# Sine products of the rotary embedding moved from VectorE to GpSimd in a two-layer hybrid trunk

## What was changed

The two sine products of each layer run on GpSimd, which starts when in4 to in7 have been taken out of PSUM (and, in the first layer, the tables are ready). VectorE leaves them out and waits for both products before its first cosine product. The cosine products, the subtraction and the addition stay on VectorE.

```diff
@@ gpsimd
-            for l in range(1, DEPTH):
-                filled(gp, l, "norm1")
-                gp.memset(words(extra2, 1024, 3072), 0.0).then_inc(ev("intra_zeroed"), 1)
+            for l in range(DEPTH):
+                if l:
+                    filled(gp, l, "norm1")
+                    gp.memset(words(extra2, 1024, 3072), 0.0).then_inc(ev("intra_zeroed"), 1)
+                else:
+                    gp.wait_ge(ev("rope_table"), 2)
+                for name in ("in4", "in5", "in6", "in7"):
+                    taken(gp, l, name)
+                for half, to in ((heads[:, :, :, 0:32], sin_x1), (heads[:, :, :, 32:64], sin_x2)):
+                    nc.gpsimd.tensor_tensor(to, half, sinT[:].unsqueeze(2).broadcast_to([P, TT, NHEADS, 32]), ALU.mult).then_inc(ev("sines"), 1)
@@ vector
                 cb = cosT[:].unsqueeze(2).broadcast_to([P, TT, NHEADS, 32])
-                sb_ = sinT[:].unsqueeze(2).broadcast_to([P, TT, NHEADS, 32])
-                V.tensor_tensor(sin_x1, x1, sb_, ALU.mult)
-                link(V.tensor_tensor(sin_x2, x2, sb_, ALU.mult))
-
                 dv.wait_ge(ev("decay"), l + 1)
                 filled(dv, l, "U0")
                 ...
+                dv.wait_ge(ev("sines"), 2 * l + 2)
                 link(V.tensor_tensor(x1, x1, cb, ALU.mult))
                 link(V.tensor_tensor(x2, x2, cb, ALU.mult))
                 V.tensor_tensor(x1, x1, sin_x2, ALU.subtract)
```

## What the kernel has to compute

```python
def rope(x, pos):
    hd = x.shape[-1]
    half = hd // 2
    inv_freq = ROPE_THETA ** (-jnp.arange(half, dtype=F32) * 2.0 / hd)
    ang = pos.astype(F32)[..., None] * inv_freq
    cos = jnp.cos(ang)[:, :, None, :]
    sin = jnp.sin(ang)[:, :, None, :]
    xf = x.astype(F32)
    x1, x2 = xf[..., :half], xf[..., half:]
    return jnp.concatenate([x1 * cos - x2 * sin, x2 * cos + x1 * sin], -1).astype(x.dtype)

def mixer_block(...):
    proj = h @ w_in
    ...
    y_a = hgrn2_mixer(a_q, a_f, a_i, a_g, lower_bound, hgrn_norm_g)
    y_b = swa_sink_mixer(rope(heads(b_q, B_HEADS), pos), rope(heads(b_k, B_KV_HEADS), pos),
                         heads(b_v, B_KV_HEADS), sinks)
    y_c = dsa_mixer(rope(heads(c_q, C_HEADS), pos), rope(heads(c_k, 1), pos)[:, :, 0], c_v,
                    rope(heads(i_q, IDX_HEADS), pos), rope(heads(i_k, 1), pos)[:, :, 0], i_w)
```

## Where the time went without the edit

| | |
|---|---|
| time, median of 3 runs | 1115.45 us (1114.68 to 1117.15) |
| profiled execution, its own time | 1117.86 us |
| span of the profiled execution | 1116.1 us |
| TensorE matmuls busy | 1018.2 us (91%) |
| VectorE busy | 505.7 us (45%) |
| ScalarE busy | 302.8 us (27%) |
| GpSimd busy | 2.7 us (0%), 10 instructions |
| HBM traffic | 332.63 MB, mean 298 GB/s |
| chain that ended last | PE 74%, DMA 18%, DVE 3%, ACT 2% |

### One profiled run, no edit

One profiled execution on the slowest core, in us unless ns is written; L12 is line 12 of the kernel. 1 busy time (PEld: TensorE's weight loads), 2 busy tenths in 40 slices (PEclk: granted clock), 3 DMA queues, 4 the chain that ended last, 5 costly groups with the idle time before them and its releaser, 6 DMA issues.

```text
span 1116.1 us, 14670 instructions
## 1 busy us (share of the span) xinstructions
PE 1018.2 (91%) x5952; PEld 689.9 (62%) x5952; DVE 505.7 (45%) x1143; ACT 302.8 (27%) x565; POOL 2.7 (0%) x10
## 2 busy tenths in 40 slices
PE   5899999999997999979979999999999989977676
PEld 3655658888786555535557555788888855533233
DVE  2134498687662434324231447865375244312224
ACT  3241221351403323223232212333331143212112
POOL 0000000000000000000000000000000000000000
PEclk9899999999998999989989999999999989989888
DMA  9881434575987779999996333555269569999993
GB/s 380 367 329 76 179 149 201 226 312 216 393 362 299 295 316 430 426 427 429 426 428 240 107 120 151 226 226 224 78 276 418 220 279 428 427 428 425 429 427 124
DMA packets 24252, 332.63 MB, mean 298 GB/s; under 512 B 2816, under 2 KB 3072, under 8 KB 4224
## 3 DMA queue, kind: packets, MB, share of 16 engines
q1 hardware_dynamic: 24192, 331.76, 72.3%
HBM read 330.70 MB, written 1.05 MB: 297 GB/s over the span
## 4 chain that ended last, share of the span: by engine, by line
PE 74%; DMA 18%; DVE 3%; ACT 2%; SPq 2%; issue 1%; another core or an unknown queue 0%; DVEq 0%
PE pair L574 16%; PE pair L630 13%; DMA extra<-in_w_down 11%; PE pair L722 8%; PE pair L892 7%; PE pair L859 4%; DMA extra<-in_w_gu 4%; PE pair L920 4%; PE pair L596 4%; PE pair L910 4%; DMA ring<-in_w_in 3%; PE pair L799 2%; PE pair L832 2%; PE pair L639 2%; SPq L481 2%; PE pair L753 1%
## 5 line engine op out<-in xcount | busy, mean ns | idle before, releaser
L574 PE MATMUL pair<-hT,ring 128*128 128x256 f32 x832 | 182.0, 380 | 0.0
L574 PEld LDWEIGHTS pair<-hT,ring 128*128 128x128 f32 x832 | 157.6, 190 | 23.5 <-issue 2.4
L630 PE MATMUL pair<-ring,hT 128*128 128x512 f32 (+1 forms) x384 | 150.9, 549 | 3.1 <-DVE gate L1322 3.1
L630 PEld LDWEIGHTS pair<-ring,hT 128*128 128x128 f32 x384 | 70.4, 190 | 73.3 <-issue 73.2
L892 PE MATMUL pair<-ring,qT 128*32 128x512 f32 x704 | 85.4, 624 | 17.0 <-DMA ring<-in_w_gu 17.0
L859 PEld LDWEIGHTS pair<-gate,hT 128*128 128x128 f32 x640 | 79.1, 202 | 19.7 <-issue 19.7
L1198 DVE SCALAR_TENSOR_TENSOR extra<-ring,cond,extra 128x512 f32<-128x512 f32 x112 | 84.2, 752 | 4.0
L859 PE MATMUL pair<-gate,hT 128*128 128x128 f32 x640 | 84.4, 288 | 1.8 <-DVE gate L1506 1.8
L892 PE MATMUL pair<-extra,qT 128*32 128x512 f32 x448 | 60.3, 671 | 19.2 <-DMA extra<-in_w_gu 19.2
L1577 DVE SCALAR_TENSOR_TENSOR xT<-pair,mod,xT 128x256 f32<-128x256 f32 x144 | 59.7, 477 | 22.9 <-PE pair L920 21.7
L920 PE MATMUL pair<-gate,bT 128*128 128x256 f32 x288 | 66.6, 384 | 0.0
(11 more groups left out here) (288 smaller groups left out, 1222.8 us busy)
## 6 DMA issues: line engine op xcount, KB each, us to landing
ring<-in_w_gu SPq DMA_DIRECT2D x38, 2048.0 KB, 24.1
extra<-in_w_gu SPq DMA_DIRECT2D x26, 2048.0 KB, 28.3
ring<-in_w_ada SPq DMA_DIRECT2D x24, 2048.0 KB, 12.0
ring<-in_w_down SPq DMA_DIRECT2D x21, 2048.0 KB, 30.8
ring<-in_w_in SPq DMA_DIRECT2D x14, 2048.0 KB, 35.5
ring<-in_w_gates SPq DMA_DIRECT2D x12, 2048.0 KB, 7.4
extra<-in_w_down SPq DMA_DIRECT2D x11, 2048.0 KB, 20.3
ring<-in_w_branch SPq DMA_DIRECT2D x6, 2048.0 KB, 7.4
```

The source lines that it names most:

```text
L574: m = mm(dst[:, j * S:(j + 1) * S], w[:, k, j * P:(j + 1) * P], rhs[:, k, :], start=k == 0, stop=k == KD - 1)
L630: m = mm(dst[:, 512 * t:512 * t + n], hT[:, k, t * P:t * P + P], w[:, k, :], start=k == 0, stop=k == KD - 1)
```

## Measured

New time over old: 0.9971, so close to no change.

The kernel with the change takes 1113.25 us (median of 10 runs, 1111.01 to 1114.98) against 1116.98 us for the kernel before on the same chips (1114.57 to 1118.45). The ratio is 0.9971, 95% interval 0.9959 to 0.9982: 3.2 us faster by the ratio, between 2.0 and 4.6 us. The ratio is not the quotient of the two medians, which lie 3.7 us apart (0.9967).

A forecast was written before the change was run, and what follows sets the result against it. TensorE was taken to set the end, held up once per layer by VectorE's late copy of U0. Winning 1.4 us per layer gave 1115.45 - 2.7 = about 1112.8 us, range 1111.0 to 1117.5.

The forecast's parts named there:

- TensorE waits about 1.5 us per layer for the copy of U0, and this can be won whole: Between U products and next matmuls: TensorE's gap behind VectorE's sine products and copy; up to 1.5 us per layer won.
- one product takes 4.1 us on GpSimd: Sine product on GpSimd: length taken as 4.1 us, between estimates of 3.3 and 5.0 us; 1.4 us won per layer.
- the same sum: Chain behind the sine products: with product length g, roping ends near 137.3 + 2g + 8.1, the weighted sums at 157.2 + 2g.
- the weighted sums behind the roping (the rotary embedding on VectorE) use up what is left, and the gain is whole up to a product of 4.05 us: VectorE's two sums end 11.8 us after roping; TensorE wants the second at 165.3, so gain whole to 4.05 us.
- beyond that length the change turns into a loss: Sums behind roping: gain whole up to a GpSimd product of 4.05 us, gone at 4.8 us, a loss beyond that.
- products of 6 us: Strongest case for slower: GpSimd product of 6 us, sums end at 169.2, 2.4 us late per layer, time 1120.2 us.
- the expert stage passes the win on: Later expert stage: its transfers follow TensorE, so it passes on the 1.4 us won per layer, 1115.45 - 2.7.

## Review

### Why the prediction came out right

**The main cause.** The gain is one VectorE copy coming earlier. (U0 is the first block of the recurrence's state; TensorE computes it in the U products and next writes the projection in3 into the bank that held it.) Before, VectorE did two sine products of 2.02 us and then the 0.69 us copy that takes the state U0 out of its PSUM bank. TensorE, through with the U products, waited 1.54 us in each layer for that bank before it could start in3. With the products on GpSimd the copy runs while TensorE is still busy, and the wait is gone: the stage is 1.58 us shorter in each layer (28.46 instead of 30.04 us from the copy that releases the sine products to the product adaB), 3.2 us together, against 3.2 us (2.0 to 4.6) measured by the ratio. That it is the order and not the engine was shown from both sides. With all work left on VectorE and only the second sine product moved behind the copy, the ratio was 0.9973, as good as the change's 0.9971. With the products on GpSimd but VectorE held 4.3 us ahead of the copy, it was 0.9998.

**The step "TensorE waits about 1.5 us per layer for the copy of U0, and this can be won whole"** was right. The trace after has no gap there in either layer.

**The step "one product takes 4.1 us on GpSimd"** was close: 3.95 us, against 2.02 us on VectorE. It had been placed between 3.3 and 5.0 us by scaling a fill of 1024 elements (0.95 us). Nothing in that scaling picks 4.1 us out of its span, and at 5.0 us the same sum gives a small loss, 0.35 us per layer, so the sign of the forecast hung on a choice that came out well. (At 5.0 us the sums would end at 157.2 + 10.0 = 167.2, where TensorE had started adaB at 166.85.) The Trainium skill (GPSIMD Engine Reference, section 3.1 on elementwise cycle accounting) gives 4497 ns for an add of 2048 elements; scaled to 1792 elements that is 3.93 us, an estimate, and the trace agrees with 3.95 us.

**The step "the weighted sums behind the roping (the rotary embedding on VectorE) use up what is left, and the gain is whole up to a product of 4.05 us"** was right for the change itself: the second of VectorE's two weighted sums ends near 162.1, and adaB, the product of TensorE that reads it, starts at 162.42, 0.3 us of slack. As the product took 3.95 us and not 4.1, the win is 1.58 us per layer where 1.4 was forecast. The forecast was 2.7 us in all and 1112.8 us; measured were 3.2 us by the ratio and 1113.25 us. That the time agrees to 0.5 us is in part luck: the forecast started from 1115.45 us, the median of three runs, and ten runs of the same kernel have 1116.98 us. The lower start and the smaller win offset each other.

**The step "beyond that length the change turns into a loss"** was right in kind. With three products per layer on GpSimd (11.8 us, the length of two products of 5.9 us) the kernel took 1120.19 us, ratio 1.0035 (1.002 to 1.0049); 1120.2 us had been named for products of 6 us. But the forecast had put the loss on the sums alone. The trace shows TensorE's transposes of the queries and keys waiting 3.0 us per layer for the finished rotary embedding first, and then running on a granted clock of 0.50 in the first layer (6.14 us where 3.12 is usual). The forecast had put this wait at nothing. That the two times agree to the hundredths is in part luck as well: the forecast was 4.8 us of loss on top of 1115.45 us, and the loss measured by the ratio was 3.9 us (2.2 to 5.5) on top of 1117.26 us. How the loss divides between wait, clock and sums in a usual execution stays open.

**The step "the expert stage passes the win on"** fits the timed totals: 3.2 us came out where 3.2 us were won. The profiled executions, one of each kernel, show less. From the first layer's `iw` copy (ScalarE's, the one that releases the sine products) to the end of the span it was 979.3 us before, 977.8 us in the changed kernel and 977.9 us in the kernel that only moved VectorE's second sine product behind the copy of U0: about 1.5 us less. In the first layer the missing part can be found. When the expert stage starts, the whole 1.58 us is there (222.8 us after `iw` in both kernels instead of 224.4), and the stage's last weights have landed 2.4 us sooner, which is more than was won before it; why is not known. TensorE waits 2.0 us for these weights in every kernel profiled. Behind that wait the kernel before kept its clock:

```profile
529.57 32.78 DMA extra<-in_w_down
...
562.40 1.93 PE pair L910 x16
564.32 1.94 PE pair L920 x8
```

The changed kernel lost it, and the same 24 matmuls took 5.51 us instead of 3.87 (the last line is the stretch from 559 to 561 us: busy us and count of PE, granted clock, DMA share, GB/s):

```profile
524.25 32.87 DMA extra<-in_w_down
...
557.16 2.47 PE pair L917 x16
559.63 3.04 PE pair L927 x8
...
559.00:561.00 2.00, 2.00 (x7) 0.50 0.96 410
```

The kernel with only VectorE's order changed shows the same fall. So from the first layer's `iw` copy to the second's only 0.46 us was left of the win (543.30 against 543.76 us). The two kernels that won nothing, with VectorE held ahead of the copy and with three products on GpSimd, kept clock 1.00 there. Whether the fall belongs to the earlier arrival or is chance, and how often it comes in timed runs, was not measured. In the second layer about 1.0 of the 1.58 us reached the end (434.5 and 434.6 us from its `iw` copy to the end of the span, against 435.5 before); where the rest went was not followed.

The two spans differ by 4.3 us, of which 2.8 us lie before the stretch of the change (the `iw` copy at 134.03 against 136.81). The gain does not need these: the kernel that only reordered VectorE's work had that copy at 136.69 and gained as much in its timed runs, and the one with three products on GpSimd had it at 134.19 and lost.

### What to carry to other kernels

When one engine waits for another, look at which instruction releases it and what stands ahead of that one in its engine's order; the cheapest cure may be to move the releasing instruction up, and that was worth as much here as giving 4 us of work per layer to an idle engine. Before moving work to GpSimd, add up the chain behind it: a product there took twice as long as on VectorE (3.95 against 2.02 us), and the change was safe by 0.3 us only, where the plain reordering leaves 1 us. Ask of every "offload" which of its two effects pays, the shorter queue or the earlier release, and test them apart.

### What the runs showed of the hardware

- With no VectorE instruction beside it that reads two tensors from SBUF (what one would do was not measured), a GpSimd product of 128x1792 float32 (one operand repeated over the heads) takes 3.95 us each time, the first as the later ones (two in 7.88, 7.87 and 7.86 us), with VectorE's copy and reductions beside it at their usual length (0.69 us, and 1.23 us for 1024 elements).
- A short idle time of TensorE can cost more than itself. In the kernel that held the copy back, TensorE waited 1.11 us, ran the U products for 2.26 us and waited 1.89 us; after that the granted clock was 0.50 (1.2 GHz) for the next 3 us, and the 32 matmuls of in3 took 15.65 us instead of 13.97; in its second layer, after the same wait, they took 13.97. After the 1.54 us wait of the kernel before the clock stayed at 1.00 (2.4 GHz) in both layers. After the 2.03 us wait for the last expert weights of the first layer it fell to 0.50 in two of the five kernels and stayed at 1.00 in three. So these waits do not decide it by their length alone.

The stretches of the first layer in the kernel that held the copy back (busy us and count of PE, granted clock, DMA share, GB/s):

```profile
138.00:141.00 3.00, 1.11 (x14) 0.99 1.02 437
141.00:144.00 3.00, 3.00 (x4) 0.50 0.07 27
144.00:147.00 3.00, 3.00 (x7) 0.94 0.00 0
```
